# Small loads on SyncE's queue, v ahead of q, and the meta tokens' matmuls one by one between q's

### What is the reference?

```python
h = concatenate([meta, x], axis=1)                      # 16 + 512 tokens
proj = rms_norm(h, norm_mix_g) @ w_in + b_in            # q 512 | k 128 | v 128 | p 512 columns
a = window_attention(q, k, v, attn_sinks)               # keys: 16 meta + a band of 128
pm = multiscale_pool(p_in, w_pool, pool_scale)          # windows 2, 4, 8, 16
h = h + concatenate([a, pm], -1) @ w_out
f = rms_norm(h, norm_ffn_g)
h = h + moe_ffn(f, w_router, b_router, w_gate, b_gate, w_up, b_up, w_down, b_down)
out = rms_norm(h, norm_final_g)[:, 16:]                 # (1, 512, 1024) float32
```

### What does the change do?

Five small constants and the biases are issued by SyncE behind the three parts of `w_in`, and no longer by ScalarE ahead of its splits. The raw biases are loaded once, as 96 rows (32 experts x gate, up, down) of 1024, where there had been three copies of each as 96 rows of 3072; the three bf16 parts are then made by copy and subtract on 1024 columns each, without the multiplication by a mask. VectorE splits u before it takes the meta tokens' transposes. TensorE computes v right behind the meta transposes; the 48 float32 matmuls of the meta tokens are put one by one behind the first 16 of the 24 matmuls of each of the first three groups of q: k and v in the first, p in the others. ScalarE and VectorE move these results out later, in between.

```diff
@@ sync
             sp.dma_start(wp, w_in[:, :, 768:1280]).then_inc(wp_in, 16)
+            sp.dma_start(bv, b_in[640:768].partition_broadcast(P)).then_inc(consts_in, 16)
+            sp.dma_start(sinks[:], a["attn_sinks"][0].partition_broadcast(P)).then_inc(consts_in, 16)
...
+            for i, name in enumerate(("b_gate", "b_up", "b_down")):
+                sp.dma_start(bias_raw[i * NE:(i + 1) * NE, :], a[name][0]).then_inc(bias_in, 16)
@@ gpsimd
-            for i in range(2):
-                g.tensor_copy(bias_parts[:], bias_raw).then_inc(bias_step, 1)
-                pool.wait_ge(bias_step, 3 + 3 * i)
-                g.tensor_scalar(bias_parts[:], bias_parts[:], minus_from[:, 1 - i:2 - i], None, ALU.mult
-                                ).then_inc(bias_step, 1)
-                pool.wait_ge(bias_step, 4 + 3 * i)
-                g.tensor_tensor(bias_raw, bias_raw, bias_parts[:], ALU.add).then_inc(bias_step, 1)
...
+            for q in range(2):
+                part = bias_parts[:, q * D:(q + 1) * D]
+                pool.wait_ge(bias_step, 1 + 2 * q)
+                g.tensor_copy(part, bias_raw).then_inc(bias_step, 1)
+                pool.wait_ge(bias_step, 2 + 2 * q)
+                g.tensor_tensor(bias_raw, bias_raw, part, ALU.subtract).then_inc(bias_step, 1)
@@ scalar
-            act.dma_start(bv, b_in[640:768].partition_broadcast(P)).then_inc(consts_in, 16)
...
-                for q in range(3):
-                    act.dma_start(bias_raw[q * NE:(q + 1) * NE, i * D:(i + 1) * D], a[name][0]).then_inc(bias_in, 16)
...
+            act.wait_ge(wp_in, 16)
             split_high_part(2)
             for c in range(4):
-                act.wait_ge(proj, 4 + c)
+                act.wait_ge(proj, 3 + c)
                 s.activation(qT[:, c, :], bank[1 + c][:], ACT.Identity, bias=col(VB_Q + c, 1)).then_inc(proj_set, 1)
+                if c == 0:
+                    act.wait_ge(meta_proj, 1)
+                    s.activation(k_prev[:, 0, 64:PREV], bank[7][:, 0:META], ACT.Identity, bias=col(VB_K, 1)
+                                 ).then_inc(meta_k_set, 1)
+                if c == 2:
+                    act.wait_ge(meta_proj, 3)
+                    for g in range(NG):
+                        i = s.activation(pT[:, g, 0:META], bank[5][:, META * g:META * (g + 1)], ACT.Identity,
+                                         bias=col(VB_P + g, 1))
+                    i.then_inc(proj_set, 1)
@@ vector
             split_low_part(0)
+            dve.wait_ge(u_T, 2 * NT + 1)
+            v.tensor_tensor(uT_meta, bank[4][:, 0:KC * META].rearrange("p (k n) -> p k n", k=KC),
+                            spread(col(VG_MIX, KC), META), ALU.mult).then_inc(u_set, 1)
             split_low_part(1)
...
+            dve.wait_ge(meta_proj, 3)
             split_low_part(2)
@@ tensor
-            pe.wait_ge(u_set, 2 * NT + 1)
-            pe.wait_ge(wp_in, 16)
-            project(bank[5][:, 0:META], lambda k: wkv[:, k, 0:128], lambda k: uT_meta[:, k, :])
-            for c in range(NG):
-                project(bank[5][:, META * (1 + c):META * (2 + c)], lambda k: wp[:, k, c * P:(c + 1) * P],
-                        lambda k: uT_meta[:, k, :])
-            project(bank[5][0:META, 128:256], lambda k: uT_meta[:, k, :], lambda k: wkv[:, k, 128:256]).then_inc(proj, 1)
             for m in range(NT):
                 i = project(bank[6][:, m * P:(m + 1) * P], lambda k: uT[:, k, m * P:(m + 1) * P],
                             lambda k: wkv[:, k, 128:256])
             i.then_inc(proj, 1)
+            def meta_of(c, second, k):
+                if c:
+                    return meta_p(2 * c - 2 + second, k)
+                return meta_v(k) if second else meta_k(k)
             pe.wait_ge(split_low, 4)
             for c in range(4):
-                project_split(bank[1 + c][:], wq_parts, c).then_inc(proj, 1)
+                if c == 0:
+                    pe.wait_ge(u_set, 2 * NT + 1)
+                if c == 1:
+                    pe.wait_ge(wp_in, 16)
+                for k in range(KC):
+                    for of_w, of_u in ((0, 0), (1, 0), (0, 1)):
+                        i = mm(bank[1 + c][:], wq_parts[of_w][:, k, c * P:(c + 1) * P], u_parts[of_u][:, k, :],
+                               start=k == 0 and of_w + of_u == 0, stop=k == KC - 1 and of_u == 1)
+                        n = 3 * k + 2 * of_u + of_w
+                        if c < 3 and n < 2 * KC:
+                            j = meta_of(c, n // KC, n % KC)
+                if c < 3:
+                    j.then_inc(meta_proj, 1)
+                i.then_inc(proj, 1)
```

More of the change, by code:

```diff
@@ L151, in build @@
         vec_rows = third[1][0:32, NG * L + D:NG * L + D + P]
-        bias_raw = third[2][0:3 * NE, 0:3 * D]
+        bias_raw = third[2][0:3 * NE, 0:D]
         meta_n = third[2][0:META, 3 * D:4 * D]
@@ L228, in build @@
         bias_use = sb("bias_use", [P, 3 * D], BF16)[:, 0:2 * D].rearrange("p (b s n) -> p b s n", b=2, s=2)
-        minus_from = sb("minus_from", [3 * NE, 2])
         from_row = sb("from_row", [P, UNROLL], U32)
@@ L249, in build @@
         v_set = sem("v_set")
+        meta_proj, meta_k_set = sem("meta_proj"), sem("meta_k_set")
         scored, max_set, exp_set, probs_set = sem("scored"), sem("max_set"), sem("exp_set"), sem("probs_set")
@@ L336, in _ @@
             sp.dma_start(wp, w_in[:, :, 768:1280]).then_inc(wp_in, 16)
+            sp.dma_start(bv, b_in[640:768].partition_broadcast(P)).then_inc(consts_in, 16)
+            sp.dma_start(sinks[:], a["attn_sinks"][0].partition_broadcast(P)).then_inc(consts_in, 16)
+            sp.dma_start(b_router[:], a["b_router"][0].partition_broadcast(P)).then_inc(consts_in, 16)
+            sp.dma_start(w_router[:], a["w_router"][0].rearrange("(k p) n -> p k n", p=P)).then_inc(consts_in, 16)
+            sp.dma_start(w_pool, a["w_pool"][0].rearrange("g c e -> c g e")).then_inc(consts_in, 16)
+            for i, name in enumerate(("b_gate", "b_up", "b_down")):
+                sp.dma_start(bias_raw[i * NE:(i + 1) * NE, :], a[name][0]).then_inc(bias_in, 16)
             w_out = a["w_out"][0].rearrange("(k p) n -> p k n", p=P)
@@ L347, in load_at @@
                 load(sp.snap(start, min_val=D * D - COLS, max_val=(NE - 1) * D * D - COLS) + COLS, u)
-            sp.wait_ge(proj, 7 + NG)
+            sp.wait_ge(proj, 6 + NG)
             sp.dma_start(g_ffn, a["norm_ffn_g"][0].partition_broadcast(P)).then_inc(g_ffn_in, 16)
@@ L360, in _ @@
             for q in range(3):
[L361 to L365, removed]
+                gate, up, down = (bias_parts[i * NE:(i + 1) * NE, q * D:(q + 1) * D].rearrange("e (h n) -> e h n", h=2)
+                                  for i in range(3))
+                sp.dma_start(bias_rows[0:NE, 0:2, q, :], gate).then_inc(bias_stored, 16)
+                sp.dma_start(bias_rows[NE:NE + 1, 0:2, q, :], gate[0:1]).then_inc(bias_stored, 16)
+                sp.dma_start(bias_rows[1:NE + 1, 2:4, q, :], down).then_inc(bias_stored, 16)
+                sp.dma_start(bias_rows[1:NE + 1, 4:6, q, :], up).then_inc(bias_stored, 16)
             sp.wait_ge(mixed, NT)
@@ L459, in _ @@
                    allow_small_or_imprecise_dtypes=True)
-            g.memset(ranks[:], -FAR)
-            g.iota(minus_from[:], pattern=[[NE, 2]], base=-2 * NE, channel_multiplier=1,
-                   allow_small_or_imprecise_dtypes=True).then_inc(consts_set, 1)
+            g.memset(ranks[:], -FAR).then_inc(consts_set, 1)
             pool.wait_ge(consts_set, 5)
@@ L468, in _ @@
                                zeros[:].unsqueeze(1).to_broadcast([CAP, 2, D // 4])).then_inc(sums_landed, 16)
[L471 to L474, removed]
-            for i in range(2):
-                g.tensor_copy(bias_parts[:], bias_raw).then_inc(bias_step, 1)
-                pool.wait_ge(bias_step, 3 + 3 * i)
-                g.tensor_scalar(bias_parts[:], bias_parts[:], minus_from[:, 1 - i:2 - i], None, ALU.mult
-                                ).then_inc(bias_step, 1)
-                pool.wait_ge(bias_step, 4 + 3 * i)
-                g.tensor_tensor(bias_raw, bias_raw, bias_parts[:], ALU.add).then_inc(bias_step, 1)
-                pool.wait_ge(bias_step, 5 + 3 * i)
-            g.tensor_copy(bias_parts[:], bias_raw).then_inc(parts_set, 1)
+            pool.wait_ge(bias_in, 16 * 3)
+            g.tensor_scalar(bias_raw[NE:2 * NE, :], bias_raw[NE:2 * NE, :], 1.0, None, ALU.add).then_inc(bias_step, 1)
+            for q in range(2):
[4 more added lines that the diff above has]
+                g.tensor_tensor(bias_raw, bias_raw, part, ALU.subtract).then_inc(bias_step, 1)
+            pool.wait_ge(bias_step, 5)
+            g.tensor_copy(bias_parts[:, 2 * D:3 * D], bias_raw).then_inc(parts_set, 1)
             pool.wait_ge(rounds_set, 1)
@@ L538, in _ @@
                 s.activation(rstd[0:n, t:t + 1], rstd[0:n, t:t + 1], ACT.Sqrt).then_inc(rooted, 1)
-            b_in = a["b_in"][0]
```

(45 more changed lines are left out.)

### Where does the old version spend its time?

The page is one execution under the profiler, slowest core; times in us unless marked ns, Lnnn a source line. Parts: engine busy times, 40 slices in busy tenths (PEclk is TensorE's granted clock), DMA queues, the critical chain, the costliest instruction groups (busy, mean ns, idle before and its releaser), DMA issues.

```text
span 1406.0 us, 18829 instructions
## 1 busy us (share of the span) xinstructions
PE 1352.6 (96%) x6513; PEld 884.9 (63%) x6513; DVE 1158.1 (82%) x1112; ACT 897.6 (64%) x816; POOL 260.6 (19%) x164
## 2 busy tenths in 40 slices
PE   6999995999999999999999999999999999999995
PEld 5887454666666666666666666666666666666663
DVE  5766127788888888888888888888888888888885
ACT  4133104577777777777777777777777777777774
POOL 2910001111111111111111111111111111111110
PEclk8899995999999999999999999999999999999998
DMA  8002904999999999999999999999999999999974
GB/s 268 1 1 80 371 32 167 336 374 373 374 373 374 370 374 362 384 369 378 374 371 372 370 375 379 369 372 372 372 373 374 380 375 370 377 370 375 377 291 141
DMA packets 121609, 453.03 MB, mean 322 GB/s; under 512 B 6809, under 2 KB 9666, under 8 KB 121586
## 3 DMA queue, kind: packets, MB, share of 16 engines
q1 hardware_dynamic: 111634, 424.91, 79.9%
q0 software_dynamic: 6464, 21.96, 6.5%
q10 hardware_dynamic: 3488, 5.85, 1.3%
HBM read 435.00 MB, written 17.70 MB: 322 GB/s over the span
## 4 chain that ended last, share of the span: by engine, by line
PE 94%; DMA 3%; DVE 1%; ACT 1%; issue 1%; SPq 0%; ACTq 0%; POOL 0%; POOLq 0%; DVEq 0%
PE bank L1207 52%; PE bank L1213 25%; PE bank L1133 4%; PE bank L1007 3%; PE bank L1034 3%; PE bank L1027 3%; PE bank L1193 2%; DMA ring<-in_w_in 1%; DMA wout<-in_w_out 1%; PE bank L1073 1%; PE bank L1081 0%; PE bank L1072 0%; PE bank L1082 0%; DMA sums<-y_both,to_row 0%; ACT high_of L602 0%
## 5 line engine op out<-in xcount | busy, mean ns | idle before, releaser
L824 DVE TENSOR_TENSOR ring_low<-ring,high_of 128x2048 fp32r<-128x2048 f32 x388 | 868.0, 2285 | 95.7 <-ACT high_of L602 95.7
L602 ACT ACTIVATE high_of<-ring 128x2048 fp32r<-128x2048 f32 x388 | 713.4, 1913 | 0.0
L1207 PE MATMUL bank<-high_of,x_split 128*80 128x512 f32 x2080 | 529.4, 396 | 0.0
L1207 PEld LDWEIGHTS bank<-high_of,x_split 128*80 128x80 f32 x2080 | 298.6, 148 | 165.9 <-issue 10.4
L1213 PE MATMUL bank<-ring_low,x_split 128*80 128x512 f32 x1040 | 283.3, 394 | 0.0
L494 POOL TENSOR_TENSOR pace<-steps 1x1 f32<-1x1 f32 x67 | 74.6, 1114 | 1077.3 <-ACT y_both L670 560.8
L1207 PE MATMUL bank<-high_of,act_split 128*80 128x512 f32 x1024 | 258.1, 394 | 0.0
L1213 PEld LDWEIGHTS bank<-ring_low,x_split 128*80 128x80 f32 x1040 | 153.7, 148 | 86.5 <-issue 0.2
L1207 PEld LDWEIGHTS bank<-high_of,act_split 128*80 128x80 f32 x1024 | 149.0, 148 | 79.5
L670 ACT ACTIVATE y_both<-bank,gate_c 80x512 f32<-80x512 f32 x64 | 40.3, 680 | 198.9 <-PE bank L1213 198.9
L1213 PE MATMUL bank<-ring_low,act_split 128*80 128x512 f32 x512 | 139.2, 394 | 0.0
(11 more groups left out here) (184 smaller groups left out, 781.0 us busy)
## 6 DMA issues: line engine op xcount, KB each, us to landing
ring<-in_w_gate SPq DMA_DIRECT2D x66, 2048.0 KB, 10.0
ring<-in_w_up SPq DMA_DIRECT2D x64, 2048.0 KB, 10.2
ring<-in_w_down SPq DMA_DIRECT2D x64, 2048.0 KB, 9.8
ring<-in_w_in SPq DMA_DIRECT2D x2, 2048.0 KB, 16.7
wout<-in_w_out SPq DMA_DIRECT2D x2, 2048.0 KB, 13.8
bias_use<-bias_rows SPq DMA_DIRECT2D x194, 3.0 KB
hx<-in_x SPq DMA_DIRECT2D x4, 512.0 KB, 4.2
sums<-hx ACTq DMA_DIRECT2D x1, 2048.0 KB, 8.3
```

The source lines that it names most:

```text
L602: s.activation(half_unit(high_of[buffer], p), half_unit(ring[ring_of[u]], p), ACT.Copy).then_inc(high_set, 1)
L824: v.tensor_tensor(half_unit(ring_low[at], p), half_unit(ring[at], p), half_unit(high_of[buffer], p), ALU.subtract).then_inc(low_set, 1)
L1207: mm(bank[first_bank + h][0:CAP, :], x[:, k0 + k, :], wh[:, k, h * COLS:(h + 1) * COLS], start=False, stop=False)
```

### What were the times without the change?

| what | value |
|---|---|
| median of 3 runs | 1409.86 us (1409.38 to 1411.79) |
| profiled execution | 1407.71 us, span 1406.0 us |
| PE / DVE / ACT / POOL busy | 96% / 82% / 64% / 19% |
| k on TensorE | 16.70, for 7.13 us |
| meta transposes | 23.76, for 0.66 us |
| small loads issued by ScalarE | 16.73 to 25.66 us |
| GpSimd on the biases | 32.08 to 74.15 us |
| load of w_out issued, and landed | 131.09, 11.3 us later |

### What was predicted before the run?

TensorE alone was taken to set the time from 25.7 to 73.9 us, everything after chained to it. q starting 20 us earlier, less 10 us of meta passes, gave 10 us gained: 1399.8 us, range 1395.0 to 1404.5.

### Faster or slower?

The kernel needs nearly the same time, 0.28% less.

The changed kernel took 1405.47 us in the median of seven runs (1403.59 to 1407.88), against 1409.86 us before (1408.43 to 1411.79): 4.4 us less, ratio 0.9972 with a 95% interval of 0.9961 to 0.9983. The forecast was 1399.8 us.

A forecast was written before the change was run, and what follows sets the result against it.

The forecast's parts named there:

- the 10 us: Whole kernel: q starts 20 us earlier, less 10 us for meta passes in q; scores, pooling and experts shift with it.
- q was to start 20 us earlier: Start of split q on TensorE: at about 32 us instead of 51.90, as v follows the meta transposes and splits end earlier.
- The meta matmuls between q's were to cost 10 us: Inside q: 96 meta passes, 8.7 us for 80 and 1.9 for v's 16, partly hidden, add 10 us to q's 22.04.
- The 14 us: Smaller miss inside q: an exposed weight load of each q matmul after a meta one makes additions 14 us, not 10.
- Everything after was to shift by as much: After q: scores, pooling and the experts, chained to TensorE, start earlier by the same 10 us.
- The way to the other side: Inside q: thin meta matmuls pull the clock to 0.56, 32 us take 57, kernel ends at 1425 us; chance of slower 0.04.
- ScalarE's freedom from issuing: Ahead of q: ScalarE, rid of 9 us of issuing, splits from about 17 instead of 25.71 us.

### Why the prediction missed: right in the moves, wrong in the sizes

The main cause of the measured outcome: the meta tokens' float32 matmuls, which ran mostly at half clock ahead of q, no longer do, but between q's they cost more than was allotted, and the clock falls elsewhere instead. q starts 17.9 us earlier (33.97 instead of 51.90) and takes 13.3 us more (35.4 instead of 22.04), so that the first scores start 4.6 us earlier (70.10 instead of 74.72); the median fell by 4.4 us, from 1409.86 to 1405.47. The direction was right, and less than half of the 10 us came. That 4.6 and 4.4 lie so close is in part chance: the profiled execution of before took 2.2 us less than its median, and that of after 2.4 us more.

- **q was to start 20 us earlier: 17.9.** That v moves ahead of q, that the splits end beneath v, and that q then starts with no wait was right: v ended near 34. VectorE ended wq's split at 31.60 us and not at 29 to 30, as it first waits for TensorE's meta transposes behind k, which came late; v still hid it. What was missing is a fall of the granted clock to half between about 14 and 21 us, where it had been at 1.00: k took 9.15 us instead of 7.13 and started 0.4 us later. It came in both profiles of the changed kernel. It came too with the loads alone under the old order (8.69 us for k), and not with the meta matmuls in one block behind v (7.13 us; there VectorE ended wq's split at 29.16 and v ended near 31.6, as forecast). What brings it on is open.
- **The meta matmuls between q's were to cost 10 us: 13.3.** This term was mis-sized. The eight for v, with 16 columns of weights between q's loads of 128, cost 0.52 us each, not 0.23. With only these eight moved into a row behind the first group of q, they took 1.92 us in all, q's stretch shrank by 2.1 us, and the kernel took 1401.74 us against 1408.36 before. The other 40 cost 9.1 us, 0.23 each, which is what a pair of passes takes at full clock anyway: nothing of them is hidden, where the forecast took them as partly hidden. The 14 us that it named for a weight load laid bare behind every meta matmul come close in size, but only v's eight lay one bare.
- **Everything after was to shift by as much.** It didn't. In both profiles of the changed kernel the clock falls to half at 72 to 79 us, at the first scores, and costs 2.8 us (59.5 instead of 56.8 us from the scores to `w_out`'s issue). From there to the first expert's bias matmul it is 107.5 us before and 107.9 after, and from that to the end 1167.0 and 1168.5; so the 1.9 us that were left at `w_out`'s issue are gone at the end of these two executions. The new order isn't shown to cause the last 1.5 us: the same stretch takes 1167.5 to 1169.1 us in the other profiles with one round of the experts. The two profiled executions of the changed kernel are among the slowest of theirs, 1407.88 and 1406.90 us, at a mean granted clock of 0.977 and 0.979; the fastest took 1403.6 at 0.981. A fall to half as long as the one at the scores, 6.7 us by the 0.72 of the 12 us from 70 to 82, takes 0.0024 off that mean (6.7 / 2 / 1406), about what tells the faster ones from the slower: they may have had one such fall less, but no trace of one was taken.
- **The way to the other side, that the thin meta matmuls pull the clock down inside q.** They did not: 1.00 from 33.5 to 69.5 us. That their 16 columns were the reason for the half clock before was never tested by itself. In one block behind v they kept 1.00 for their first 8 us, and then the clock fell too.
- **ScalarE's freedom from issuing.** It was named as part of the path but never priced by itself, and the sign hangs on it. The new order with the old loads and biases took 1418.92 us, 10.6 more than before: q waited 6.2 us for VectorE's split, and about 20 us at half clock came with it. Most of that wait is ScalarE's, whose splits started at 26.05 us instead of 17.25; GpSimd's longer work beside VectorE adds some 0.8. The loads and biases alone gave nothing, 1408.38 against 1408.45 us. Only both together gain.
- **Is the interleaving what gains?** Not as the changed kernel has it. With the meta matmuls in one block behind v the kernel took 1403.6 us, 4.8 less than before. At full clock the block takes 11.2 us, less than the 13.3 between q's; the clock fell inside it and took 4.7 us more. One form pays in weight loads, the other in clock, and the first scores start at 70.1 us in both. The mixed form, with v's eight in a row and the other 40 between q's, was the fastest: 1401.03 to 1402.67 us, against 1403.23 to 1405.44 for the block.

In sum, against the forecast of 10 us at the first scores: 3.3 us more in q and 2.1 less in its start leave 4.6. The range (1395.0 to 1404.5 us) allowed for 14 us in q, but for no fall of the clock outside of it.

### What carries over to other kernels?

When thin float32 matmuls run at half clock, first look whether they can go behind dense work with no pause ahead of them; a plain block there gained as much here as weaving them all in one by one. Where matmuls are woven into others, measure those with weights of another width by themselves: here eight of them cost 0.52 us each when woven in and 0.24 in a row. And price the release of a helper engine by what a late operand does to TensorE: q started 4.0 us later here behind a wait of 6.2, and the first scores 12.3 us later, as the clock stayed at half for some 20 us. Last, look at the clock of stretches that the change doesn't touch: the falls in k and at the scores cost 2.0 and 2.8 us here, the mis-sized term 3.3.

### What did the runs show of the hardware that was not expected?

- A weight load of 16 columns between loads of 128 starts late, and so does the next of 128: the gaps are 0.24 and 0.21 us. In a row a meta matmul of v takes 0.24 us, between q's 0.52.
- A weight load has a part that doesn't depend on its width. The Trainium skill, "TensorE: Matmul & The Clock Gate", "LDWEIGHTS (loading the stationary operand)", puts a load at its columns over 1.2 in ns. That is 107 ns for 128 columns, 67 for 80, 53 for 64 and 13 for 16, an estimate by that page. Four groups of float32 loads in the changed kernel, of q, the experts, the attention and the meta v, have means of 190, 148, 136 and 94 ns, each 81 to 83 longer: for these the trace agrees with what a column adds and not with the whole. Other groups differ, as the transposes of 80 tokens, with 142 ns at 128 columns. The row of the 64 columns:

```profile
L1105 PEld LDWEIGHTS bank<-work,ring 128*64 128x64 f32 x32 | 3.9, 136 | 0.0
```

- The granted clock falls at places that move with small edits. A fall in k came in five of the six profiles with the new loads (both of the changed kernel, 42 of the meta matmuls left out, v's in a row, loads alone; not with the meta matmuls in one block, though that kernel is the same up to k) and in neither of the two with the old ones. The one at the first scores came only in both profiles of the changed kernel. The Trainium skill, "TensorE: Matmul & The Clock Gate", "What's actually happening", says that where the clock changes varies from run to run of one kernel. The two profiles of one kernel agree in the places and differ in length: 0.57 and 0.79 of full speed from 14 to 22 us.
- VectorE's small copies took microseconds beside GpSimd. In the new order with the old bias work one copy of 128x64 took 7.95 us, and it ended with GpSimd's operation (both at 48.7 to 48.8 us):

```profile
40.83 7.95 DVE L761 COPY ring<-ring 128x64 f32<-128x64 f32 x1
```

```profile
40.63 8.09 POOL L479 TENSOR_SCALAR bias_parts<-bias_parts,minus_from 96x3072 bf16<-96x3072 bf16 x1
```

With the 1024-wide biases the longest such copy of the changed kernel took 2.03 us, beside 2.19 us of GpSimd. None of this stood on the path to the first scores of the changed kernel.
